# The eighth v tile in the context pair's slot, and the mixing's bias row two slots later

## The chip, the cores and the metric

The kernel runs on the 8 cores of one Trainium2 chip. Each core computes one of the 8 batch entries by itself; there is no exchange between cores. The metric is the device time of the slowest core, in microseconds.

## The reference, cut to what matters

```python
zc = project(ctx, sh_c, sc_c, norm_g, w_in[:, :1024])        # 256 context rows, only columns xa
xc_c = short_conv(zc, conv_w, conv_b)
_, hf_c, hb_c = rglru_bidir(xc_c, zeros, zeros, *lru_p)       # final context states
zx = project(x, sh_x, sc_x, norm_g, w_in)                     # RMSNorm, modulate, 2048 x 5120
xa, ga, u, v, gb = split_proj(zx)                             # 1024 columns each
y_l, _, _ = rglru_bidir(short_conv(xa, conv_w, conv_b), hf_c, hb_c, *lru_p)
vn = layernorm(gelu(v)) * ln_g + ln_b                         # over all 1024 columns
mixed = einsum('gpq,bnqgc->bnpgc', w_s, vn) + b_s             # chunks of 128 positions, 8 groups
y_s = gelu(u) * mixed
x = x + g_x * (concat(y_l * silu(ga), y_s * silu(gb)) @ w_out)
return rmsnorm(x, final_g)
```

The layer norm of v needs a whole row of v (all 1024 columns), so the kernel computes all of v ahead of the rest. The mixing is linear, so `ln_b` and `b_s` are folded into one row of biases, `Bt`: the row sums of `w_s`, times `ln_b`, plus `b_s`.

## The kernel before

The program is written as five instruction streams, one for each engine, in the order of the code; engines meet only through semaphores. It has three parts: nine slots in which tokens are normalised, transposed and projected to v; a loop over 8 heads (gates, scans, mixing); and the output projection.

**The nine slots.** A slot `s_` brings in two tiles of 128 tokens. Eight slots are the pairs of x, slot 4 (`CSLOT`) is the context pair, for which no v is computed. A pair passes through these steps:
- SP loads its two tiles into `xin` (`tile_in`, six buffers; a load waits until `xs` of the tile six before is done).
- ACT squares and sums each (`act_sq`, L489); DVE scales and adds eps (`dve_ms`, L719); POOL takes the power -0.5 (`pool_rstd`, L385); DVE scales the tile (`dve_xs`, L726, one instruction a tile, into three buffers `xs`).
- PE transposes the two tiles (`pe_tr`, L990, 16 instructions) into banks of PSUM, once ACT and DVE have emptied these of the slot before.
- ACT and DVE take four of the eight pieces each, modulate and store them in `xmT` (`act_xm`, L498; `dve_xm`, L733).
- PE computes two tiles of v, 16 matmuls of 512 columns each (`pe_v`, L910). `v0` and `v1` belong to slot 0, and so on.
- ACT applies GELU into `gv` (`act_v`, L420), DVE takes the layer norm's statistics (`dve_bn`: L704 twice, L706, L708), POOL the power -0.5 (`pool_vrs`, L404), DVE normalises into `V` (`dve_vhat`, L714).

Below, "transposes of slot k" is `pe_tr(k)`, which PE has one slot ahead of the v tiles of pair k; "statistics", "normalisation", "xs", "ms" and "xm" are the DVE steps named above.

PE's outputs in this part take turns on two pairs of PSUM banks (pairs 2 and 3) in the order of the list `fill`; the transposes have the others. `pe_free` waits until the former user of a pair is emptied: a v tile by its GELU, `Bt` by the last of its eight DVE instructions (`dve_bt`, L753), `xa` by DVE's convolution (L617). `xa` is the first head's projection, in three pieces, put into slots 5, 7 and 8; `Bt` needs two matmuls (L1030).

```python
            for x in mine:
                fill.append((2 + nf % 2, x))
                nf += 1
```

DVE, ACT and POOL run a slot's steps in an order written out by hand, in which the second tile of a pair comes in the next slot.

Of the kernel before, what the change touches and what calls it, by code (L numbers as in the profile page):

```python
# [34 lines left out]
def build_nc():  # L35
# [33 lines left out]
    with contextlib.ExitStack() as es:  # L69
# [20 lines left out]
        with contextlib.ExitStack() as s1:  # L90
# [54 lines left out]
        p_mk, p_mod, p_tr, p_v, p_gx, p_bt, p_xa, p_u, p_gb, p_ga, p_mix, p_gate, p_pt, p_o = [sem(n) for n in (  # L145
            "p_mk", "p_mod", "p_tr", "p_v", "p_gx", "p_bt", "p_xa", "p_u", "p_gb", "p_ga", "p_mix", "p_gate", "p_pt", "p_o")]
# [25 lines left out]
        def xpair(slot):  # L172
            return slot if slot < CSLOT else slot - 1

        fill = []
        nf = 0
        for s_ in range(9):
            mine = [] if s_ == CSLOT else [("v", 2 * xpair(s_), 0), ("v", 2 * xpair(s_) + 1, 0)]
            mine += {2: [("bt", 0, 0)], 5: [("xa", 0, 0)], 7: [("xa", 0, 1)], 8: [("xa", 0, 2), ("gx", 0, 0)]}.get(s_, [])
            for x in mine:  # L180
                fill.append((2 + nf % 2, x))
                nf += 1
# [128 lines left out]
        def pool_program(e):  # L311
            e.memset(ident, 0.0).then_inc(g_idz)
            e.wait_ge(g_idz, 1)
            e.affine_select(out=ident, in_=ident, pattern=[[-1, 128]], compare_op=ALU.not_equal,
                            fill=1.0, base=0, channel_multiplier=1).then_inc(g_ident)
            e.memset(ones_b, 1.0).then_inc(g_ones)
            e.memset(der[:, Q_NEGH:Q_NEGH + 1], -0.5).then_inc(g_negh)
            xm3 = k3(xmT[:], XP)
            e.memset(xm3[:, :, 0:1], 0.0).then_inc(g_pad)
            e.memset(xm3[:, :, 1 + C:X0], 0.0).then_inc(g_pad)  # L320
            e.memset(xm3[:, :, X0 + T:XP], 0.0).then_inc(g_pad)
            e.wait_ge(g_negh, 1)
            for t in range(4):
                pool_rstd(e, t)
            e.wait_ge(a_cast, 12)
            e.wait_ge(v_cast, 12)
            e.dma_start(out=wsTb[:], in_=wsT_d[:, :]).then_inc(d_ws, 16)
            load_slice(e, 0, 0, d_rx)
            for s_ in range(9):
                if s_ >= 1 and s_ - 1 != CSLOT:  # L330
                    pool_vrs(e, 2 * xpair(s_ - 1) + 1)
                if s_ <= 6:
                    pool_rstd(e, 2 * s_ + 4)
                    pool_rstd(e, 2 * s_ + 5)
                if s_ != CSLOT:
                    pool_vrs(e, 2 * xpair(s_))
                if s_ == 1:
                    load_slice(e, 1, 2048, d_ru)
                    load_wg(e, 0)
                if s_ == 2:  # L340
                    e.wait_ge(p_mod, 1)
                    e.dma_start(out=k3(adab[:], 1024), in_=adawv[:, :, 2048:3072]).then_inc(d_adg, 16)
                if s_ == 5:
                    load_slice(e, 3, 1024, d_rga)
                    load_slice(e, 2, 4096, d_rgb)
                    load_wg(e, 1)
            pool_vrs(e, 15)
            e.wait_ge(p_xa, 3)
            load_slice(e, 0, 128, d_rx)
            e.wait_ge(p_ga, 2)  # L350
            load_slice(e, 3, 1024 + 128, d_rga)
            e.wait_ge(p_gb, 2)
            load_slice(e, 2, 4096 + 128, d_rgb)
            e.wait_ge(p_u, 2)
            load_slice(e, 1, 2048 + 128, d_ru)
            for h in range(7):
                if h < 6:
                    e.wait_ge(p_gate, 12 * (h + 1))
                    load_wg(e, h + 2)
                    e.wait_ge(p_xa, 3 * (h + 2))  # L360
                    load_slice(e, 0, (h + 2) * 128, d_rx)
                    e.wait_ge(p_ga, 2 * (h + 2))
                    load_slice(e, 3, 1024 + (h + 2) * 128, d_rga)
                if h == 1:
                    e.dma_start(out=k3(W16[:, 4096:8192], 1024), in_=woutv[:, 8:12, :]).then_inc(d_wob[0], 16)
                if 2 <= h <= 4:
                    k0 = (12, 0, 4)[h - 2]
                    e.dma_start(out=k3(wo16_d[:, (h - 2) * 4096:(h - 1) * 4096], 1024), in_=woutv[:, k0:k0 + 4, :]).then_inc(d_wc[h - 2], 16)
                if h < 6:
                    e.wait_ge(p_gb, 2 * (h + 2))  # L370
                    load_slice(e, 2, 4096 + (h + 2) * 128, d_rgb)
                    e.wait_ge(p_u, 2 * (h + 2))
                    load_slice(e, 1, 2048 + (h + 2) * 128, d_ru)
                e.wait_ge(v_gg, 2 * h + 4)
                for i in range(2):
                    pool_sum(e, h, i)
                    pool_y(e, h, i)
            for tg in range(16):
                so = 64 + (tg % 4) * 4
                e.wait_ge(v_oms, tg + 1)  # L380
                e.tensor_tensor(out=st3[:, so + 2:so + 3], in0=st3[:, so + 1:so + 2], in1=der[:, Q_NEGH:Q_NEGH + 1], op=ALU.pow).then_inc(g_ors)
# [19 lines left out]
        def pool_vrs(e, n):  # L401
            so = (n % 4) * 16
            e.wait_ge(v_ve, n + 1)
            e.tensor_tensor(out=st3[:, so + 15:so + 16], in0=st3[:, so + 14:so + 15], in1=der[:, Q_NEGH:Q_NEGH + 1], op=ALU.pow).then_inc(g_vrs)  # L404
# [11 lines left out]
        def act_v(e, n):  # L416
            e.wait_ge(p_v, n + 1)
            if n >= 4:
                e.wait_ge(v_vh, n - 3)
            e.activation(out=gv[:, (n % 4) * D:(n % 4 + 1) * D], in_=pslice(fpair("v", n, 0), 1024), func=AF.Gelu_apprx_tanh).then_inc(a_gv)  # L420
# [103 lines left out]
        def act_program(e):  # L524
# [20 lines left out]
            act_xm(e, 1)  # L545
            act_wcast(e, 1, 1)
            for s_ in range(9):
                if s_ >= 1 and s_ - 1 != CSLOT:
                    act_v(e, 2 * xpair(s_ - 1) + 1)
                if s_ == 6:  # L550
                    e.wait_ge(d_conv, 32)
                    act_tap(e, 0, 0)
                if s_ == 8:
                    act_tap(e, 0, 1)
                if s_ <= 6:
                    act_sq(e, 2 * s_ + 4)
                    act_sq(e, 2 * s_ + 5)
                if 1 <= s_ <= 7:
                    act_xm(e, s_ + 1)
                if s_ != CSLOT:  # L560
                    act_v(e, 2 * xpair(s_))
            act_v(e, 15)
            act_tap(e, 0, 2)
            e.wait_ge(p_gx, 1)
# [192 lines left out]
        def dve_program(e):  # L757
# [40 lines left out]
            dve_xm(e, 1)  # L798
            dve_wcast(e, 1, 1)
            for s_ in range(9):  # L800
                if s_ >= 1 and s_ - 1 != CSLOT:
                    dve_bn(e, 2 * xpair(s_ - 1) + 1)
                    dve_vhat(e, 2 * xpair(s_ - 1))
                if s_ == 3:
                    dve_bt(e)
                if s_ == 6:
                    e.wait_ge(d_conv, 32)
                    dve_conv(e, 0, 0)
                if s_ == 8:
                    dve_conv(e, 0, 1)  # L810
                if s_ <= 6:
                    dve_ms(e, 2 * s_ + 4)
                    dve_ms(e, 2 * s_ + 5)
                if 1 <= s_ <= 7:
                    dve_xm(e, s_ + 1)
                if s_ <= 6:
                    dve_xs(e, 2 * s_ + 4)
                    dve_xs(e, 2 * s_ + 5)
                if s_ >= 1 and s_ - 1 != CSLOT:
                    dve_vhat(e, 2 * xpair(s_ - 1) + 1)  # L820
                if s_ != CSLOT:
                    dve_bn(e, 2 * xpair(s_))
            dve_bn(e, 15)
            dve_vhat(e, 14)
            dve_conv(e, 0, 2)
# [175 lines left out]
        def pe_program(e):  # L1001
# [14 lines left out]
            for s_ in range(1, 9):  # L1016
                if s_ <= 7:
                    pe_tr(e, s_ + 1)
                if s_ != CSLOT:
                    n = 2 * xpair(s_)  # L1020
                    pe_v(e, n, 0)
                    pe_v(e, n, 1).then_inc(p_v)
                    pe_v(e, n + 1, 0)
                    pe_v(e, n + 1, 1).then_inc(p_v)
                if s_ == 2:
                    c = pe_free(e, "bt", 0, 0)
                    e.wait_ge(d_ws, 16)
                    e.wait_ge(g_ones, 1)
                    for hf in range(2):
                        i = e.matmul(pslice(c + hf * 512, 512), lhsT=ones_b, rhs=wsTb[:, hf * 512:(hf + 1) * 512], start=True, stop=True)  # L1030
                    i.then_inc(p_bt)
                if s_ == 5:
                    e.wait_ge(g_pad, 3)
                    pe_xa(e, 0, 0)
                if s_ == 7:
                    pe_xa(e, 0, 1)
# [120 lines left out]
```

## Time and profile before

| | before |
|---|---|
| time, median of 3 runs | 572.17 us (571.61 to 572.26) |
| the profiled execution | 569.89 us |
| its span on the slowest core | 568.4 us (cores: 566.0 to 568.4) |
| busy: PE, DVE, ACT, POOL | 84%, 80%, 68%, 24% |
| chain that ended last | PE 65%, DVE 16%, issue 8%, DMA 6%, ACT 4% |

The span runs from the first to the last instruction of a core. A busy share is a mean over three parts with different limits; what the change touches is read from the timelines of the nine slots.

### The profile page before, as it was taken

What the parts mean: (1) busy time and instruction counts of PE and PEld (TensorE: products, weight loads), DVE (VectorE), ACT (ScalarE), POOL (GpSimd) and SP (SyncE); (2) the same over time, 40 slices, a digit from 0 to 9 for tenths busy, and PEclk for the clock granted to TensorE, in tenths of its full rate; (3) what the DMA queues carried; (4) which work ended last, traced back from release to release, by engine and by line L of the source; (5) the groups of instructions that cost most, each with busy time, mean ns of one, the idle gap of its engine ahead of it and who ended that gap; (6) DMA issues with size and microseconds to landing.
All of it is one profiled execution on the core that took longest, in us unless ns stands there. A gap on an engine that the chain in (4) does not pass through costs nothing.

```text
span 568.4 us, 7679 instructions; the slowest of 8 cores (566.0 to 568.4 us)
## 1 busy us (share of the span) xinstructions
PE 477.1 (84%) x2456; PEld 235.9 (41%) x2498; DVE 453.6 (80%) x455; ACT 386.0 (68%) x391; POOL 135.3 (24%) x135
## 2 busy tenths in 40 slices
PE   0136995998998998889989989979898899999992
PEld 0133554554444444344444443434443344444441
DVE  1234797687446999999999999999999978778784
ACT  2446775543389999989899899999898960212211
POOL 0001352221101117117145062071150320100101
PEclk9997898999998999998999999989999899999997
DMA  8999899520323432924844828716200692566642
GB/s 236 324 336 310 235 166 192 77 21 1 37 20 28 38 29 51 125 29 65 87 45 71 106 39 98 77 42 58 25 37 1 198 334 97 186 193 203 196 149 111
DMA packets 56199, 66.38 MB, mean 117 GB/s; under 512 B 40416, under 2 KB 40416, under 8 KB 54752
## 3 DMA queue, kind: packets, MB, share of 16 engines
q0 software_dynamic: 40800, 15.99, 27.5%
q1 hardware_dynamic: 15360, 49.89, 26.6%
q8 instruction: 21, 0.34, 0.3%
q14 instruction: 18, 0.15, 0.1%
HBM read 70.33 MB, written 14.68 MB: 150 GB/s over the span
## 4 chain that ended last, share of the span: by engine, by line
PE 65%; DVE 16%; issue 8%; DMA 6%; ACT 4%; DVEq 0%; SPq 0%; POOLq 0%; POOL 0%; ACTq 0%
PE ps L931 22%; PE ps L977 19%; PE ps L920 8%; PE ps L910 8%; DMA V<-ada_w 5%; PE ps L961 5%; DVE xc L617 5%; PE ps L990 2%; DVE ps L690 2%; DVE ti L630 2%; ACT ti L457 2%; DMA xmT<-wo 1%; DVE st L704 1%; DVE gub L685 1%; DVE V L697 1%
## 5 line engine op out<-in xcount | busy, mean ns | idle before, releaser
L931 PE MATMUL ps<-xmT,wr 128*128 128x512 bf16 x752 | 172.5, 378 | 5.2 <-ACT ti L457 4.2
L931 PEld LDWEIGHTS ps<-xmT,wr 128*128 128x128 bf16 x768 | 73.6, 97 | 94.8 <-issue 9.9
L920 PE MATMUL ps<-xmT,wr 128*128 128x388 bf16 x384 | 72.2, 348 | 19.2 <-DVE V L697 19.2
L617 DVE SCALAR_TENSOR_TENSOR xc<-ps,par,xc 128x770 f32<-128x770 f32 x72 | 72.1, 1017 | 5.0
L910 PE MATMUL ps<-W,xmT 128*128 128x512 bf16 x248 | 60.9, 403 | 11.2 <-ACT W L510 8.6
L306 POOL DMA_DIRECT2D wr<-w_in x32 | 31.6, 987 | 159.6 <-PE ps L931 148.0
L920 PEld LDWEIGHTS ps<-xmT,wr 128*128 128x128 bf16 x384 | 38.9, 102 | 50.1 <-issue 26.5
L630 DVE SCALAR_TENSOR_TENSOR ti<-ti,xc 128x2307 f32<-128x2307 f32 x16 | 40.2, 2548 | 11.1 <-ACT ti L457 11.1
L391 POOL TENSOR_TENSOR ti<-ti 128x1024 f32<-128x1024 f32 x14 | 33.1, 2365 | 57.2 <-DVE gub L685 57.2
L910 PEld LDWEIGHTS ps<-W,xmT 128*128 128x128 bf16 x256 | 26.2, 103 | 43.2 <-issue 18.4
L961 PE MATMUL ps<-xcb,wg 128*128 128x512 bf16 (+1 forms) x153 | 39.9, 357 | 5.0 <-ACT W L436 2.8
L636 DVE TENSOR_TENSOR ti<-ti,tr 128x2307 f32<-128x2307 f32 x16 | 40.4, 2562 | 3.8 <-ACT tr L482 3.8
L457 ACT ACTIVATE tr<-ps,der 128x1024 f32<-128x1024 f32 (+1 forms) x48 | 40.5, 909 | 0.0
L457 ACT ACTIVATE ti<-ps,der 128x1024 f32<-128x1024 f32 (+1 forms) x48 | 39.8, 911 | 0.0
L607 ACT ACTIVATE gub<-tr 128x1024 f32<-128x1024 f32 x8 | 8.5, 1057 | 45.9 <-DVE tr L874 45.9
L475 ACT ACTIVATE tr<-tr,der 128x2307 f32<-128x2307 f32 x16 | 37.0, 2312 | 1.5
L977 PE MATMUL ps<-xmT,V 128*128 128x512 bf16 x119 | 34.9, 392 | 3.1 <-DMA xmT<-wo 2.5
L467 ACT ACTIVATE a<-tr,der 128x2307 f32<-128x2307 f32 x16 | 36.9, 2306 | 0.1
L645 DVE TENSOR_TENSOR_SCAN ti<-a,ti 128x2048 f32<-128x2048 f32 x8 | 35.9, 4484 | 0.8
L420 ACT ACTIVATE gv<-ps 128x1024 f32<-128x1024 f32 x16 | 16.4, 1025 | 27.2 <-PE ps L910 27.0
L482 ACT ACTIVATE tr<-tr 128x2307 f32<-128x2307 f32 x16 | 33.3, 2120 | 0.1
L977 PE MATMUL ps<-xmT 128*128 128x512 bf16 x128 | 32.8, 379 | 0.0
(109 smaller groups left out, 745.4 us busy)
## 6 DMA issues: line engine op xcount, KB each, us to landing
V<-ada_w SPq DMA_DIRECT2D x8, 1024.0 KB, 14.2
xin<-x SPq DMA_DIRECT2D x16, 512.0 KB, 12.6
wr<-w_in POOLq DMA_DIRECT2D x32, 256.0 KB, 6.2
out<-tr SPq DMA_DIRECT2D x16, 512.0 KB, 3.6
V<-w_in SPq DMA_DIRECT2D x4, 1024.0 KB, 14.0
gub<-x SPq DMA_DIRECT2D x8, 512.0 KB, 4.6
a<-x SPq DMA_DIRECT2D x8, 512.0 KB, 4.8
yspill<-ystg SPq DMA_DIRECT2D x12, 256.0 KB, 2.0
```

The costliest lines, as they stand in the source:

```text
L457: e.activation(out=dst[:, c0:c1], in_=pslice(fpair("g", h, j), c1 - c0), func=AF.Tanh, scale=0.5, bias=der[:, hbo + col:hbo + col + 1]).th ...
L467: e.activation(out=a[:, 0:NV], in_=tr[:, 0:NV], func=AF.Exp, scale=der[:, Q_CH + col:Q_CH + col + 1], bias=der[:, Q_CH + col:Q_CH + col + ...
L475: e.activation(out=tr[:, 0:NV], in_=tr[:, 0:NV], func=AF.Exp, scale=der[:, Q_CL + col:Q_CL + col + 1], bias=der[:, Q_CL + col:Q_CL + col + ...
L617: e.scalar_tensor_tensor(out=xcp, in0=src[:, :, tp:tp + 385], scalar=par[:, P_CW + h * 4 + tp:P_CW + h * 4 + tp + 1], in1=xcp, op0=ALU.mul ...
L630: e.scalar_tensor_tensor(out=ti[:, 0:NV], in0=ti[:, 0:NV], scalar=1.0, in1=xc[:, 0:NV], op0=ALU.add, op1=ALU.mult).then_inc(v_w)
L636: e.tensor_tensor(out=ti[:, 0:NV], in0=ti[:, 0:NV], in1=trs[s % 2][:, 0:NV], op=ALU.mult).then_inc(v_u)
L645: e.tensor_tensor_scan(out=ti[:, XO:NV], data0=a[:, XO:NV], data1=ti[:, XO:NV], initial=ti[:, C - 1:C], op0=ALU.mult, op1=ALU.add).then_in ...
L910: i = e.matmul(pslice(c + hf * 512, 512), lhsT=xmT[:, k * XP + o:k * XP + o + 128], rhs=W16[:, k * 1024 + hf * 512:k * 1024 + (hf + 1) * 5 ...
L920: m = e.matmul(pslice(c + b * 512, 388), lhsT=wr[:, k * 128:(k + 1) * 128], rhs=xmT[:, k * XP + o:k * XP + o + 388], start=(k == 0), stop= ...
L931: m = e.matmul(pslice(c + b * 512, 512), lhsT=wr[:, slot * 1024 + k * 128:slot * 1024 + (k + 1) * 128], rhs=xmT[:, k * XP + o:k * XP + o + ...
L961: m = e.matmul(pslice(c + q0 - c0, q1 - q0), lhsT=wg2[:, wo:wo + 128], rhs=xcb[:, q0:q1], start=True, stop=True)
L977: m = e.matmul(pslice(c + hf * 512, 512), lhsT=lt, rhs=wo[:, hf * 512:(hf + 1) * 512], start=(first and kc == kcs[0]), stop=(last and kc = ...
```

## The change

The v tiles are given to slots by a table, `VT`. Slots 0 to 2 and 5 to 8 hold two as before; slot 3 holds `v6` alone, and the context pair's slot 4, which held none, holds `v7`. The two `Bt` matmuls move from the end of slot 2 to the end of slot 4 on PE, and DVE's eight `Bt` instructions from slot 3 to slot 5. In `fill`, `Bt` now stands between `v7` and `v8`, so that its pair of banks goes to `v9`, where it went to `v7`.

```diff
+        VT = ((0, 1), (2, 3), (4, 5), (6,), (7,), (8, 9), (10, 11), (12, 13), (14, 15))
...
-            mine = [] if s_ == CSLOT else [("v", 2 * xpair(s_), 0), ("v", 2 * xpair(s_) + 1, 0)]
-            mine += {2: [("bt", 0, 0)], 5: [("xa", 0, 0)], 7: [("xa", 0, 1)], 8: [("xa", 0, 2), ("gx", 0, 0)]}.get(s_, [])
+            mine = [("v", n, 0) for n in VT[s_]]
+            mine += {4: [("bt", 0, 0)], 5: [("xa", 0, 0)], 7: [("xa", 0, 1)], 8: [("xa", 0, 2), ("gx", 0, 0)]}.get(s_, [])
...
-                if s_ >= 1 and s_ - 1 != CSLOT:
-                    pool_vrs(e, 2 * xpair(s_ - 1) + 1)
+                if s_ >= 1 and len(VT[s_ - 1]) == 2:
+                    pool_vrs(e, VT[s_ - 1][1])
...
-                if s_ != CSLOT:
-                    pool_vrs(e, 2 * xpair(s_))
+                pool_vrs(e, VT[s_][0])
...
-                if s_ >= 1 and s_ - 1 != CSLOT:
-                    act_v(e, 2 * xpair(s_ - 1) + 1)
+                if s_ >= 1 and len(VT[s_ - 1]) == 2:
+                    act_v(e, VT[s_ - 1][1])
...
-                if s_ >= 1 and s_ - 1 != CSLOT:
-                    dve_bn(e, 2 * xpair(s_ - 1) + 1)
-                    dve_vhat(e, 2 * xpair(s_ - 1))
-                if s_ == 3:
+                if s_ >= 1:
+                    if len(VT[s_ - 1]) == 2:
+                        dve_bn(e, VT[s_ - 1][1])
+                    dve_vhat(e, VT[s_ - 1][0])
+                if s_ == 5:
                     dve_bt(e)
...
-                if s_ >= 1 and s_ - 1 != CSLOT:
-                    dve_vhat(e, 2 * xpair(s_ - 1) + 1)
-                if s_ != CSLOT:
-                    dve_bn(e, 2 * xpair(s_))
+                if s_ >= 1 and len(VT[s_ - 1]) == 2:
+                    dve_vhat(e, VT[s_ - 1][1])
+                dve_bn(e, VT[s_][0])
...
-                if s_ != CSLOT:
-                    n = 2 * xpair(s_)
+                for n in VT[s_]:
                     pe_v(e, n, 0)
                     pe_v(e, n, 1).then_inc(p_v)
-                    pe_v(e, n + 1, 0)
-                    pe_v(e, n + 1, 1).then_inc(p_v)
-                if s_ == 2:
+                if s_ == 4:
```

On PE, from the transposes of slot 3 to the first `xa`, before (L990 are transposes, 16 to a slot; L910 the v tiles, 16 to a tile; L1030 the two `Bt` matmuls; L920 `xa`):

```order
L990 MATMUL ps<-ystg,xs 128x128 x16
L910 MATMUL ps<-W,xmT 128x512 x32
L1030 MATMUL ps<-wsTb,ystg 128x512 x2
L990 MATMUL ps<-ystg,xs 128x128 x16
L910 MATMUL ps<-W,xmT 128x512 x32
L990 MATMUL ps<-ystg,xs 128x128 x32
L910 MATMUL ps<-W,xmT 128x512 x32
L920 MATMUL ps<-xmT,wr 128x388 x16
```

The same stretch of PE in the changed kernel, where `Bt` has L1027:

```order
L990 MATMUL ps<-ystg,xs 128x128 x16
L910 MATMUL ps<-W,xmT 128x512 x32
L990 MATMUL ps<-ystg,xs 128x128 x16
L910 MATMUL ps<-W,xmT 128x512 x16
L990 MATMUL ps<-ystg,xs 128x128 x16
L910 MATMUL ps<-W,xmT 128x512 x16
L1027 MATMUL ps<-wsTb,ystg 128x512 x2
L990 MATMUL ps<-ystg,xs 128x128 x16
L910 MATMUL ps<-W,xmT 128x512 x32
L920 MATMUL ps<-xmT,wr 128x388 x16
```

The 32 transposes of slots 5 and 6, which stood in a row, now have `v7` and `Bt` between them.

On DVE, from the normalisation of `v4` on, before (L714 normalisation, L753 `Bt`, L719 ms, L733 xm, L726 xs, L704 to L708 statistics):

```order
L714 TENSOR_SCALAR V<-gv,st 128x8x128
L753 SCALAR_TENSOR_TENSOR Bt<-ps,par,gub 128x128 x8
L719 TENSOR_SCALAR ystg<-ystg 128x1 x2
L733 TENSOR_SCALAR xmT<-ps,der 128x256 x4
L726 TENSOR_SCALAR xs<-xin,ystg 128x1024 x2
L714 TENSOR_SCALAR V<-gv,st 128x8x128
L704 BN_STATS st<-gv 128x6 x2
L706 BN_AGGR st<-st 128x2
L708 TENSOR_SCALAR st<-st 128x1
L704 BN_STATS st<-gv 128x6 x2
L706 BN_AGGR st<-st 128x2
L708 TENSOR_SCALAR st<-st 128x1
```

And in the changed kernel from the statistics of `v6` to `Bt`:

```order
L704 BN_STATS st<-gv 128x6 x2
L706 BN_AGGR st<-st 128x2
L708 TENSOR_SCALAR st<-st 128x1
L714 TENSOR_SCALAR V<-gv,st 128x8x128
L719 TENSOR_SCALAR ystg<-ystg 128x1 x2
L733 TENSOR_SCALAR xmT<-ps,der 128x256 x4
L726 TENSOR_SCALAR xs<-xin,ystg 128x1024 x2
L704 BN_STATS st<-gv 128x6 x2
L706 BN_AGGR st<-st 128x2
L708 TENSOR_SCALAR st<-st 128x1
L714 TENSOR_SCALAR V<-gv,st 128x8x128
L753 SCALAR_TENSOR_TENSOR Bt<-ps,par,gub 128x128 x8
```

`Bt` stands behind the ms, xm and xs of two more slots; the statistics of `v6` and of `v7` are each followed at once by that tile's own normalisation, where before the second tile's statistics stood between.

## Rows read from the trace of the kernel before

**Rows 1.** Spans and granted clocks by core.

```profile
core 2: 568.2 us, clock 0.971
...
core 4: 568.4 us, clock 0.964
```

**Rows 2.** Timeline of PE, 60 to 165 us: start, us, instructions [idle before <-releaser].

```profile
78.20 0.59 PE L1030 MATMUL ps<-wsTb,ystg 128*128 128x512 bf16 x2
78.63 1.91 PE L990 MATMUL ps<-ystg,xs 128*128 128x128 f32 x16
80.38 3.62 PE L910 MATMUL ps<-W,xmT 128*128 128x512 bf16 x15
84.69 3.61 PE L910 MATMUL ps<-W,xmT 128*128 128x512 bf16 x16 [0.70 <-DVE Bt L753]
88.14 1.91 PE L990 MATMUL ps<-ystg,xs 128*128 128x128 f32 x16
95.60 3.65 PE L990 MATMUL ps<-ystg,xs 128*128 128x128 f32 x16 [5.55 <-DVE xs L726]
99.47 7.65 PE L910 MATMUL ps<-W,xmT 128*128 128x512 bf16 x31 [0.22 <-issue]
106.95 2.80 PE L920 MATMUL ps<-xmT,wr 128*128 128x388 bf16 x16
109.59 1.91 PE L990 MATMUL ps<-ystg,xs 128*128 128x128 f32 x16
...
134.51 3.61 PE L910 MATMUL ps<-W,xmT 128*128 128x512 bf16 x16 [1.37 <-DVE xc L617]
```

**Rows 3.** Windows of 1 us: busy time by engine, PEclk, DMA share, GB/s.

```profile
95.00:96.00 1.00, 0.40 (x2) 0.43 (x3) 1.00 (x3) 0.86 (x2) 0.00 (x0) 0.50 0.91 205
```

**Rows 4.** Timeline of DVE, 60 to 165 us, same columns.

```profile
81.45 0.81 DVE L714 TENSOR_SCALAR V<-gv,st 128x1024 bf16<-128x1024 f32 x1
82.18 2.15 DVE L753 SCALAR_TENSOR_TENSOR Bt<-ps,par,gub 128x128 f32<-128x128 f32 x8
84.25 0.20 DVE L719 TENSOR_SCALAR ystg<-ystg 128x1 f32<-128x1 f32 x2
...
86.18 1.41 DVE L726 TENSOR_SCALAR xs<-xin,ystg 128x1024 f32<-128x1024 f32 x2
...
88.22 1.28 DVE L704 BATCH_NORM_STATS2 st<-gv 128x6 f32<-128x512 f32 x2
...
89.92 0.15 DVE L708 TENSOR_SCALAR st<-st 128x1 f32<-128x1 f32 x1
90.02 1.29 DVE L704 BATCH_NORM_STATS2 st<-gv 128x6 f32<-128x512 f32 x2
...
94.50 1.41 DVE L726 TENSOR_SCALAR xs<-xin,ystg 128x1024 f32<-128x1024 f32 x2
```

**Rows 5.** Timeline of DVE, 20 to 60 us: a round trip to POOL.

```profile
45.46 0.15 DVE L719 TENSOR_SCALAR ystg<-ystg 128x1 f32<-128x1 f32 x1 [1.39 <-ACT ystg L489]
46.42 0.75 DVE L726 TENSOR_SCALAR xs<-xin,ystg 128x1024 f32<-128x1024 f32 x1 [0.80 <-POOL ystg L385]
```

**Rows 6.** Timeline of ACT, 60 to 165 us: the GELU of tile 6.

```profile
84.14 1.02 ACT L420 ACTIVATE gv<-ps 128x1024 f32<-128x1024 f32 x1 [0.51 <-PE ps L910]
```

**Rows 7.** DMA issues of SP's queue, 87 to 89 us: KB each, us to landing.

```profile
xin<-x SPq DMA_DIRECT2D x2, 512.0 KB, 11.2
```

**Rows 8.** Timeline of POOL, 60 to 165 us.

```profile
92.03 1.03 POOL L404 TENSOR_TENSOR st<-st,der 128x1 f32<-128x1 f32 x1 [1.26 <-DVE st L708]
```

**Rows 9.** Timeline of PE on core 2, 60 to 150 us.

```profile
94.89 3.63 PE L990 MATMUL ps<-ystg,xs 128*128 128x128 f32 x16 [5.56 <-DVE xs L726]
...
107.91 1.91 PE L990 MATMUL ps<-ystg,xs 128*128 128x128 f32 x16
```

**Rows 10.** Timeline of PE, 165 to 330 us: waits in the head loop.

```profile
178.97 4.47 PE L920 MATMUL ps<-xmT,wr 128*128 128x388 bf16 x16 [2.61 <-DVE V L697]
...
218.20 2.80 PE L920 MATMUL ps<-xmT,wr 128*128 128x388 bf16 x16 [2.62 <-DVE V L697]
```

More of the change, by code:

```diff
@@ L559, in act_program @@
                     act_xm(e, s_ + 1)
-                if s_ != CSLOT:
-                    act_v(e, 2 * xpair(s_))
+                act_v(e, VT[s_][0])
             act_v(e, 15)
@@ L1018, in pe_program @@
                     pe_tr(e, s_ + 1)
-                if s_ != CSLOT:
-                    n = 2 * xpair(s_)
+                for n in VT[s_]:
                     pe_v(e, n, 0)
                     pe_v(e, n, 1).then_inc(p_v)
-                    pe_v(e, n + 1, 0)
-                    pe_v(e, n + 1, 1).then_inc(p_v)
-                if s_ == 2:
+                if s_ == 4:
                     c = pe_free(e, "bt", 0, 0)
```

## The prediction

> **What bounds the kernel now.** I read the table of cores first: core 4 is the slowest at 568.4 us, core 2 stands 0.2 behind it [rows 1]. The profiled execution took 569.89 us, so 1.49 us lie outside the span; the median of the three timed runs is 572.17, 2.28 us more. Sums are made against the span, and what they save is taken off the median. About 0.2% (1.1 us) is what a measurement of this kernel can tell from no change.
>
> The change touches only the stretch of the nine slots, about 60 to 142 us of core 4. So next I read PE's timeline there, for the idle times in brackets [rows 2]. A full slot is one group of transposes (1.75 us from start to start, 78.63 to 80.38) and two tiles v (3.45 us each, 84.69 to 88.14). Three waits stand out: 0.70 us ahead of v7 for the bias rows Bt; 5.55 us ahead of the transposes of slot 6, for the scaled rows xs of DVE; 1.37 us ahead of v15. Behind the long wait PE also runs slowly: those transposes take 3.65 us where the others take 1.91, v8 and v9 together 7.48 (99.47 to 106.95) where two tiles need 6.90. In that stretch the granted clock is 0.50, the level of 1.2 GHz [rows 3]. From the start of the transposes of slot 6 to that of slot 7 (109.59) pass 13.99 us.
>
> What PE waits for stands in DVE's timeline [rows 4]: no row there has a bracket, so DVE is full from 81.45 to the xs at 94.50, and PE's 5.55 us are DVE's backlog. Slots 3 and 4 gave DVE the eight Bt instructions and two sets of statistics, while PE had only transposes in slot 4.
>
> **The change, step by step, on core 4.** No instruction is added or removed; each lane's order changes. DVE's pieces, from start to start [rows 4]: a normalisation 0.73 (81.45 to 82.18); Bt 2.07 (to 84.25); the two ms and four xm 1.93 (84.25 to 86.18); two xs 1.31 (86.18 to 88.22 is 2.04, less a normalisation); statistics of a tile 1.80 (88.22 to 90.02), their last instruction 1.70 after the first (89.92). PE starts transposes 1.10 us after the first xs (94.50 to 95.60), and the tile that waits for Bt 2.51 after its start (82.18 to 84.69) [rows 2, 4].
>
> A new wait comes with it. With one tile in slots 3 and 4, DVE goes from the statistics of v6 straight to its normalisation, and the same for v7; POOL must take the root between. Before, another tile's statistics stood there. The nearest row is a round trip of the same kind: 0.96 us from DVE's instruction (45.46) to the dependent one (46.42) [rows 5]. The normalisation thus starts 1.70 + 0.96 = 2.66 after the statistics began, not 1.80: 0.86 us per tile, twice. Behind it on DVE stand ms, xm and xs, for which PE waits.
>
> DVE after, from 81.45: normalisation of v4 to 82.18; ms, xm of slot 4 to 84.11; xs of slot 5 to 85.42; normalisation of v5 to 86.15; statistics of v6, POOL, its normalisation from 88.81 to 89.54; ms, xm of slot 5 to 91.47; xs of slot 6 to 92.78; statistics of v7 and POOL to 95.44; its normalisation to 96.17; then Bt. PE may start v9, which now takes Bt's pair of banks, at 96.17 + 2.51 = 98.68.
>
> PE after: transposes of slot 4 at 78.20, where the Bt matmuls stood [rows 2]; v6 from 79.95 to 83.40; transposes of slot 5 at 84.11 + 1.10 = 85.21; v7 from 86.96 to 90.41; the Bt matmuls (0.43) to 90.84; transposes of slot 6 at 91.47 + 1.10 = 92.57, to 94.32; v8 to 97.77. Then v9 waits 0.91 us for Bt, runs from 98.68 to 102.13, the first xa (2.64, 106.95 to 109.59) to 104.77, where the transposes of slot 7 start. Before: 109.59. **Core 4 gains 4.82 us**: 3.03 because the xs of slot 6 comes at 91.47 in place of 94.50 (Bt 2.07 and v7's statistics 1.80 leave, one POOL trip of 0.86 comes), and 1.79 because the stretch from the transposes of slot 6 to those of slot 7 is 12.20 long and not 13.99 (full clock, less the wait for Bt).
>
> What must hold beside it. ACT's GELU starts 3.76 us after a tile does (80.38 to 84.14) and takes 1.02 [rows 2, 6]: v6 is ready at 84.73, needed at 86.15; v7 at 91.74, needed at 92.78. The transposes of slot 5 end at 86.96, DVE wants them at 89.54. The x tiles of the last slot are issued when the xs of slot 5 is done, 2.07 us earlier than before, and land 11.2 us later, near 96 [rows 7]; ACT comes to them after the first xa, past 102. Of the other DMAs none is made to wait for more; the weight slices on POOL's queue stand behind the root of v8, which comes earlier too. Later stages wait on engines' counts alone, so they move with it. Bt costs nothing later: its first reader comes in the head loop.
>
> Bounds of the POOL trip, which no row shows for this operand: 0 more if something hid it, which moves v9 1.72 us forward (then PE would be ready at about the same time: 97.77 - 0.86); at most one further POOL operation ahead in its queue, 1.03 us [rows 8], twice 2.06 back. I take 0.96, the row nearest to it, an operation of the same shape with DVE at rest. Core 4's gain lies between 2.8 and 6.5.
>
> The other cores differ in how far PE was ahead of DVE. DVE's part is the same, so the new stretch is 12.20 there too. On core 2 the old one was 13.02 (94.89 to 107.91) [rows 9], so it gains 3.03 + 0.82 = 3.85 and ends at 568.2 - 3.85 = 564.35, behind core 4's 563.58 [rows 1]. The slowest core therefore improves by 568.4 - 564.35 = 4.05, with the bounds 1.8 to 5.6 on core 2's count. 572.17 - 4.1 = **568.1 us**.
>
> One rule speaks against this. Before, one long pause brings the clock down; the pause of 1.37 us did not, v15 ran its 16 matmuls in 3.61 as v7 did behind 0.70 [rows 2]. Pauses of 2.61 and 2.62 us in the head loop were followed once by slow matmuls (4.47) and once by fast (2.80) [rows 10]. After the change one pause of 5.55 becomes three, of 1.81, 1.73 and 0.91, nearer to the harmless ones. The Trainium skill, "TensorE: Matmul & The Clock Gate", section "A second HAM failure mode: psum-queue depth-cycling", tells of a kernel whose many small idles between groups of matmuls, while it cycled through PSUM banks, made the clock swing between the two levels, so that bursts paid for the warm-up again. By that rule the stretch would keep or widen its slow part; by the rows it goes. I go by the rows and keep the rule as rivals.
>
> **Rivals.** (a) *The clock falls once more, at the pause of 1.73.* Then the transposes, v8, v9 and xa take 13.99 as they did, and hide the wait for Bt; 3.03 of the gain stay: 569.1. For it: the pauses of 2.62 that went either way. Against: 1.37 did not.
> (b) *The clock stays down through all three pauses, slower.* From 85.21 PE has transposes 1.75, v7 3.45, Bt 0.43, transposes 1.75, v8 and v9 6.90, xa 2.64: 16.92 us. At half clock they take 33.84 and the transposes of slot 7 start at 119.05, 9.46 us later than before: 581.6. It decides from the point where 4.82 + 0.91 = 5.7 us of the work behind the transposes of slot 6 run at half clock.
> (c) *The gain is given back.* If the last x tiles landed 10 us later than that row says [rows 7], ACT's squares of slot 8 would start where they did, and nothing is won: 572.2. The same if the change did less to the order than its table says, but PE's and DVE's rows show both moves.
> (d) *The POOL trip is hidden or the other cores profit as core 4 does*: up to 5.6 to 6.5 us, 566.
>
> **How the numbers follow.** Forecast 0.74 (gain 2.8 to 5.3 on the slowest core); (a) 0.10; (b) 0.03; (c) 0.06; (d) 0.07. The range 566.4 to 570.3 reaches from the bound of the hidden trip (5.6) to that of the long one (1.8), holds (a), and leaves out (b), (c) and the end of (d). Faster by over 0.2%: 0.74 + 0.10 + 0.07 = 0.91; same 0.06; slower 0.03.
>
> **What would show it.** On core 4 of the changed kernel: PE pauses of about 1.8, 1.7 and 0.9 us in place of 0.70 and 5.55; the last released by Bt; two DVE idles of about 0.8 behind POOL, ahead of the normalisations of v6 and v7; transposes of slot 6 in 1.91 and not 3.65; from them to those of slot 7 12.2 us on every core. It is wrong if the clock reads 0.50 there, if v7's GELU keeps DVE waiting, or if a wait grows behind 105 us.

## The result

The changed kernel takes 568.48 us (median of 6 runs, 568.09 to 569.03), the kernel before 572.21 beside it: ratio 0.994, interval [0.9926, 0.9953]. Run again beside the experiments it came to 0.9921 [0.9908, 0.9934]. The forecast was 568.1, faster.

PE's timeline of core 4 in the changed kernel, in the columns of [rows 2]:

```profile
77.69 1.91 PE L990 MATMUL ps<-ystg,xs 128*128 128x128 f32 x16
...
84.71 1.94 PE L990 MATMUL ps<-ystg,xs 128*128 128x128 f32 x16 [1.66 <-DVE xs L726]
...
89.94 0.59 PE L1027 MATMUL ps<-wsTb,ystg 128*128 128x512 bf16 x2
92.06 1.94 PE L990 MATMUL ps<-ystg,xs 128*128 128x128 f32 x16 [1.53 <-DVE xs L726]
...
98.18 3.61 PE L910 MATMUL ps<-W,xmT 128*128 128x512 bf16 x16 [0.72 <-DVE Bt L753]
...
104.27 1.91 PE L990 MATMUL ps<-ystg,xs 128*128 128x128 f32 x16
```

The one wait of 5.55 us and the slow transposes behind it are gone. Three short waits stand in their place, and the transposes of slot 6 take 1.94. I call *the stretch* what passes from the end of v5 on PE to the transposes of slot 7: it was 109.59 - 78.20 = 31.39 [rows 2] and is 104.27 - 77.69 = 26.58. What follows it, up to the matmuls for the output gate's row, is called *the rest*; it is 31.0 us in both.

DVE of the same core:

```profile
80.94 0.81 DVE L714 TENSOR_SCALAR V<-gv,st 128x1024 bf16<-128x1024 f32 x1
...
88.30 0.81 DVE L714 TENSOR_SCALAR V<-gv,st 128x1024 bf16<-128x1024 f32 x1 [0.80 <-POOL st L405]
...
90.96 1.41 DVE L726 TENSOR_SCALAR xs<-xin,ystg 128x1024 f32<-128x1024 f32 x2
92.28 1.28 DVE L704 BATCH_NORM_STATS2 st<-gv 128x6 f32<-128x512 f32 x2
...
94.93 0.81 DVE L714 TENSOR_SCALAR V<-gv,st 128x1024 bf16<-128x1024 f32 x1 [0.80 <-POOL st L405]
95.66 2.15 DVE L753 SCALAR_TENSOR_TENSOR Bt<-ps,par,gub 128x128 f32<-128x128 f32 x8
```

DVE starts this part 0.51 us earlier than the trace of before did (80.94 for 81.45 [rows 4]); with that taken off, the prediction had the xs of slot 6 at 90.96 and Bt at 95.66. Both stand there, and both POOL trips idle DVE for 0.80.

Not every core looks like this. Core 1 of the changed kernel, PE:

```profile
76.82 1.91 PE L990 MATMUL ps<-ystg,xs 128*128 128x128 f32 x16
84.99 3.44 PE L990 MATMUL ps<-ystg,xs 128*128 128x128 f32 x16 [2.81 <-DVE xs L726]
...
92.35 1.94 PE L990 MATMUL ps<-ystg,xs 128*128 128x128 f32 x16
99.06 3.61 PE L910 MATMUL ps<-W,xmT 128*128 128x512 bf16 x16 [1.32 <-DVE Bt L753]
105.15 1.91 PE L990 MATMUL ps<-ystg,xs 128*128 128x128 f32 x16
```

There PE was further ahead of DVE, the first wait is 2.81 us, the transposes behind it take 3.44, and the stretch is 28.33. The granted clock reads 0.50 from 85 to 88 us of this core, in the columns of [rows 3]:

```profile
86.00:87.00 1.00, 1.00 (x7) 1.00 (x6) 1.00 (x3) 0.00 (x0) 0.00 (x0) 0.50 1.13 193
```

Core 2 has 28.02 behind a wait of 2.31, core 7 has 26.90 behind one of 1.98 and no slow transposes; the other five have 26.58 or 26.59. Below, a core's *lag* is what passes from its transposes of slot 4 to those of slot 5 beyond the 7.02 us of core 4; on core 1 that is 84.99 - 76.82 - 7.02 = 1.15.

### The profile page after: what moved, and what is told of

Its sections match the earlier page's. It is cut to its first block, busy times and chain, and to the rows that moved or that the text cites. A ratio compares the mean times of both kernels' runs of the same rounds, so it can differ in the third digit from the quotient of the medians.

```text
span 567.1 us, 7721 instructions; the slowest of 8 cores (563.8 to 567.1 us)
## 1 busy us (share of the span) xinstructions
PE 477.8 (84%) x2498; PEld 233.9 (41%) x2498; DVE 453.4 (80%) x455; ACT 386.2 (68%) x391; POOL 133.6 (24%) x135
## 3 DMA queue, kind: packets, MB, share of 16 engines
q1 hardware_dynamic: 15360, 49.89, 26.4%
## 4 chain that ended last, share of the span: by engine, by line
PE 64%; DVE 16%; issue 7%; DMA 7%; ACT 4%; DVEq 0%; POOL 0%; SPq 0%; POOLq 0%; ACTq 0%
PE ps L931 22%; PE ps L977 19%; PE ps L910 8%; PE ps L920 7%; DMA V<-ada_w 6%; PE ps L961 5%; DVE xc L617 5%; DVE ti L630 3%; DVE ps L690 2%; PE ps L990 2%; ACT ti L458 2%; DVE gub L685 1%; DMA xmT<-wo 1%; DVE V L697 1%; ACT gub L429 1%
## 5 line engine op out<-in xcount | busy, mean ns | idle before, releaser
L931 PE MATMUL ps<-xmT,wr 128*128 128x512 bf16 x768 | 174.7, 378 | 4.3 <-ACT ti L458 4.3
L920 PE MATMUL ps<-xmT,wr 128*128 128x388 bf16 x384 | 72.1, 347 | 19.7 <-DVE V L697 19.7
L910 PE MATMUL ps<-W,xmT 128*128 128x512 bf16 x256 | 61.5, 399 | 10.3 <-ACT W L511 8.2
L308 POOL DMA_DIRECT2D wr<-w_in x32 | 30.1, 942 | 159.8 <-PE ps L931 149.9
L920 PEld LDWEIGHTS ps<-xmT,wr 128*128 128x128 bf16 x384 | 38.8, 102 | 50.4 <-issue 26.9
L392 POOL TENSOR_TENSOR ti<-ti 128x1024 f32<-128x1024 f32 x14 | 33.1, 2364 | 57.8 <-DVE gub L685 57.8
L910 PEld LDWEIGHTS ps<-W,xmT 128*128 128x128 bf16 x256 | 25.9, 102 | 42.3 <-issue 17.4
L977 PE MATMUL ps<-xmT,V 128*128 128x512 bf16 x128 | 36.8, 395 | 2.4 <-DMA xmT<-wo 2.4
L997 PE MATMUL ps<-ystg,adab 128*128 128x2 bf16 x128 | 4.6, 165 | 34.4 <-ACT adab L506 34.4
L421 ACT ACTIVATE gv<-ps 128x1024 f32<-128x1024 f32 x16 | 16.4, 1025 | 24.6 <-PE ps L910 24.4
```

Of the source, the lines that this page charges most:

```text
L910: i = e.matmul(pslice(c + hf * 512, 512), lhsT=xmT[:, k * XP + o:k * XP + o + 128], rhs=W16[:, k * 1024 + hf * 512:k * 1024 + (hf + 1) * 5 ...
L920: m = e.matmul(pslice(c + b * 512, 388), lhsT=wr[:, k * 128:(k + 1) * 128], rhs=xmT[:, k * XP + o:k * XP + o + 388], start=(k == 0), stop= ...
L931: m = e.matmul(pslice(c + b * 512, 512), lhsT=wr[:, slot * 1024 + k * 128:slot * 1024 + (k + 1) * 128], rhs=xmT[:, k * XP + o:k * XP + o + ...
L977: m = e.matmul(pslice(c + hf * 512, 512), lhsT=lt, rhs=wo[:, hf * 512:(hf + 1) * 512], start=(first and kc == kcs[0]), stop=(last and kc = ...
```

## The experiments

All were timed beside the kernel before, whose median was 570.9 to 571.2 there. The stretches and rests are those of the cores of one profile each.

| kernel | median us | ratio and interval | stretch by core | rest |
|---|---|---|---|---|
| before (beside the change's first runs) | 572.21 | 1 | 31.3 to 31.5 | 31.0 |
| Bt later alone | 569.18 | 0.9964 [0.9951, 0.9978] | seven 28.7, one 30.4 | 31.0 |
| v7 moved alone | 568.36 | 0.9951 [0.9934, 0.9969] | five 27.8 to 28.1, three 29.0 | 31.0 |
| the change, again | 566.95 | 0.9921 [0.9908, 0.9934] | four 26.6, four 28.2 | 31.0 |
| POOL trips hidden | 565.23 | 0.9898 [0.9878, 0.9918] | one 24.4, seven 26.4 to 26.9 | 31.6 |
| before, pause filled | 569.05 | 0.9960 [0.9947, 0.9973] | 28.7 to 29.8 | 31.0 |
| trips hidden, first pause filled | 565.00 | 0.9893 [0.9881, 0.9906] | 24.4 to 25.3 | 31.6 |
| the change, first pause filled | 566.61 | 0.9920 [0.9908, 0.9933] | 26.6 to 27.4 | 31.0 |
| xs first in slots 3 to 6 | 566.87 | 0.9923 [0.9910, 0.9936] | 22.2 to 23.6 | 33.1 to 34.8 |
| and second convolution first | 562.98 | 0.9863 [0.9846, 0.9879] | 23.0 to 23.4 | 31.3 |

**Bt later alone.** To the kernel before, in `fill`, on DVE and on PE:

```diff
-            mine += {2: [("bt", 0, 0)], 5: [("xa", 0, 0)], 7: [("xa", 0, 1)], 8: [("xa", 0, 2), ("gx", 0, 0)]}.get(s_, [])
+            mine += {4: [("bt", 0, 0)], 5: [("xa", 0, 0)], 7: [("xa", 0, 1)], 8: [("xa", 0, 2), ("gx", 0, 0)]}.get(s_, [])
...
-                if s_ == 3:
+                if s_ == 5:
                     dve_bt(e)
...
-                if s_ == 2:
+                if s_ == 4:
                     c = pe_free(e, "bt", 0, 0)
```

> The kernel before with the bias row alone made two slots later on PE and DVE; v6 and v7 both stay in slot 3. Measured on a core from the end of v5 on PE (before: first Bt matmul, 78.20) to the transposes of slot 7 (109.59): 31.4 us before, 26.6 in the changed kernel. Theory (two parts add up: Bt's 2.07 us leave DVE's road to the xs of slot 6, v7's statistics leave it too, and the long pause that brings the clock down goes only when both do): DVE reaches the xs of slot 6 at about 92.7, PE still pauses 4.7 us ahead of the transposes of slot 6 and these still run at half clock (3.65), so the stretch is about 29.6 and the time 1.8 us below before (ratio 0.997). Rival (the bias row is the whole of it): the stretch is about 26.6 and the time as in the changed kernel (0.994). Rival (Bt only moves on to stand ahead of v9): stretch 31.4, ratio 1.000.

Core 0, PE, from the transposes of slot 4 to those of slot 7:

```profile
78.30 1.91 PE L990 MATMUL ps<-ystg,xs 128*128 128x128 f32 x16
86.96 1.91 PE L990 MATMUL ps<-ystg,xs 128*128 128x128 f32 x16
93.97 2.96 PE L990 MATMUL ps<-ystg,xs 128*128 128x128 f32 x16 [4.68 <-DVE xs L726]
106.97 1.91 PE L990 MATMUL ps<-ystg,xs 128*128 128x128 f32 x16
```

The xs came 1.7 us earlier, as worked out, and the wait is 4.68. The slow part behind it is shorter than I gave it: 12.9 to 13.0 us to the transposes of slot 7 on seven cores in place of 13.99, so the stretch is 28.7 where I expected 29.6. Bt is neither the whole gain nor without one.

**v7 moved alone.** The changed kernel with those three numbers put back to 2, 3 and 2.

> The changed kernel with the bias row back in its old slots (PE slot 2, DVE slot 3); v7 alone in slot 4. Theory: Bt's 2.07 us stand ahead of the xs of slot 5 again, so PE pauses about 3.3 us ahead of the transposes of slot 5 and about 2.2 ahead of those of slot 6, and v9 waits for nothing. With the clock full after both, the stretch from the end of v5 to the transposes of slot 7 is 27.7 us, the time 3.7 below before (0.9935); with one fall of the clock, 28.7 to 29.4, 2.0 to 2.7 below (0.9955). Rival (v7's move brings nothing without the later Bt): 31.4, ratio 1.000.

Core 0, PE:

```profile
86.69 3.50 PE L990 MATMUL ps<-ystg,xs 128*128 128x128 f32 x16 [3.29 <-DVE xs L726]
94.05 1.94 PE L990 MATMUL ps<-ystg,xs 128*128 128x128 f32 x16 [0.29 <-issue]
105.37 1.91 PE L990 MATMUL ps<-ystg,xs 128*128 128x128 f32 x16
```

Each part alone takes 2.7 and 3.6 us off a core's stretch, together 4.8: they share what they remove, since the one long wait can go only once. Here the clock fell behind the first wait on all cores: the transposes of slot 5 took 3.3 to 3.7 us, and on core 0 the granted clock was 0.50 from 87 to 90 us. Where that wait was 3.3 to 3.6 the fall cost nothing, as the slow work only used up the wait of 2.2 us that I had expected ahead of the transposes of slot 6 (0.29 is left on core 0); where it was 3.9 to 4.1 it did cost (29.0).

**The pause of the kernel before, filled.** On PE, behind the transposes of slot 5 that stand in slot 4:

```diff
+                if s_ == CSLOT:
+                    c = pe_free(e, "v", 8, 0)
+                    for k in range(22):
+                        e.matmul(pslice(c, 512), lhsT=xmT[:, X0:X0 + 128], rhs=W16[:, 0:512], start=True, stop=True)
```

> The kernel before with 22 extra matmuls of 512 columns (about 4.7 us) in the 5.55 us pause of PE ahead of the transposes of slot 6, written to the banks that v8 overwrites; their results are used by nothing. Theory (the slow transposes and v8 are the clock's answer to the pause): the transposes start where they did, take 1.91 and not 3.65, and from them to those of slot 7 pass 11.3 us in place of 13.0 to 14.0; the time falls by 1.7 to 2.7 us (ratio 0.996). Rival (they are slow for another reason: PSUM banks taking turns, or transfers beside them): 3.65 and 13.0 to 14.0 stay, ratio 1.000; if the fillers hold the transposes back, slower.

Core 0, PE:

```profile
88.49 1.91 PE L990 MATMUL ps<-ystg,xs 128*128 128x128 f32 x16
90.24 4.91 PE L1028 MATMUL ps<-W,xmT 128*128 128x512 bf16 x22
95.95 1.94 PE L990 MATMUL ps<-ystg,xs 128*128 128x128 f32 x16 [0.80 <-DVE xs L726]
97.72 7.07 PE L910 MATMUL ps<-W,xmT 128*128 128x512 bf16 x32
...
107.27 1.91 PE L990 MATMUL ps<-ystg,xs 128*128 128x128 f32 x16
```

The same wait for DVE ends at the same place (17.41 us after the end of v5, 17.40 on core 4 of before), but the transposes take 1.94, and 11.3 us pass to those of slot 7 on every core. The granted clock is 1.00 where it was 0.50 before [rows 3]:

```profile
96.00:97.00 1.00, 1.00 (x10) 1.00 (x11) 1.00 (x4) 0.21 (x2) 0.00 (x0) 1.00 1.12 199
```

So the slow 13.0 to 14.1 were the clock's, and the clock's part of the old loss was 1.7 to 2.8 us. The Trainium skill, "TensorE: Matmul & The Clock Gate", section "HAM oscillation — how this bites in real kernels", advises, for a loop whose waits for DMA let the clock fall, to do more of the matmuls ahead of each wait so that PE stays warm, at the full clock. This run agrees, even with work that nobody needs: 22 matmuls in the pause kept the clock at 1.00.

**The change again, and with its first pause filled.** The edit is the same with 7 matmuls behind v6, into the banks of v7.

> The changed kernel itself, beside the next three. In its first profile six cores needed 26.6 to 26.9 us from the end of v5 on PE to the transposes of slot 7, and two, where PE stood further ahead of DVE and the pause ahead of the transposes of slot 5 was 2.3 and 2.8 us in place of 1.7, needed 28.0 and 28.3. Theory: 26.6 plus what the first pause is longer than 1.66, plus up to 1 us where the transposes of slot 5 run over 2.4 us; ratio 0.994 of before. Rival (the gain of its first runs was in part the spread between cores' starts): ratio 0.997 or more.

> The changed kernel with the same 7 extra matmuls behind v6 and no other edit. Theory: cores whose first pause is 1.7 keep their 26.6 us, so the road over DVE and Bt is what bounds them and not the clock; cores with a longer pause lose the slow transposes of slot 5 and come to 26.6 plus their lag (27.2 to 27.7 in place of 28.0 to 28.3). Time as the changed kernel or up to 0.8 us less (ratio 0.993 to 0.994). Rival (the clock still costs something on all cores behind the short pauses): under 26 us on all.

The repeated change on core 4, DVE:

```profile
88.53 0.81 DVE L714 TENSOR_SCALAR V<-gv,st 128x1024 bf16<-128x1024 f32 x1 [0.80 <-POOL st L405]
...
93.28 1.29 DVE L704 BATCH_NORM_STATS2 st<-gv 128x6 f32<-128x512 f32 x2 [0.68 <-ACT gv L421]
...
95.94 0.81 DVE L714 TENSOR_SCALAR V<-gv,st 128x1024 bf16<-128x1024 f32 x1 [0.80 <-POOL st L405]
96.67 2.15 DVE L753 SCALAR_TENSOR_TENSOR Bt<-ps,par,gub 128x128 f32<-128x128 f32 x8
```

This core's PE waited 2.50 us ahead of the transposes of slot 5 and ran them in 3.21. So v7 and its GELU came late, v7's statistics waited 0.68 for them, and Bt and v9 moved with them: stretch 28.20. With the pause filled, core 0:

```profile
76.61 1.91 PE L990 MATMUL ps<-ystg,xs 128*128 128x128 f32 x16
84.49 1.94 PE L990 MATMUL ps<-ystg,xs 128*128 128x128 f32 x16 [1.00 <-DVE xs L726]
91.84 1.94 PE L990 MATMUL ps<-ystg,xs 128*128 128x128 f32 x16 [1.53 <-DVE xs L726]
97.96 3.61 PE L910 MATMUL ps<-W,xmT 128*128 128x512 bf16 x16 [0.73 <-DVE Bt L753]
104.05 1.91 PE L990 MATMUL ps<-ystg,xs 128*128 128x128 f32 x16
```

This core lags by as much (7.88 us from the transposes of slot 4 to those of slot 5, 7.86 on the core above), its transposes take 1.94, and its stretch is 27.44. The clock costs the lagging cores 0.8 us (28.20 for 27.44); what else they have beyond 26.6 is their lag. Cores without lag keep 26.6: there DVE and Bt are the bound. In time the fillers changed nothing that shows.

**POOL trips hidden.** To the changed kernel, on DVE; the normalisation of a lone tile goes behind the xs:

```diff
                     if len(VT[s_ - 1]) == 2:
                         dve_bn(e, VT[s_ - 1][1])
-                    dve_vhat(e, VT[s_ - 1][0])
+                        dve_vhat(e, VT[s_ - 1][0])
...
-                if s_ >= 1 and len(VT[s_ - 1]) == 2:
-                    dve_vhat(e, VT[s_ - 1][1])
+                if s_ >= 1:
+                    dve_vhat(e, VT[s_ - 1][-1])
```

> The changed kernel, but in slots 4 and 5 DVE normalises the lone tile of the slot before (v6, v7) behind the xs and not ahead of the ms, so that POOL's root is taken while DVE does ms, xm and xs; Bt then comes right behind the statistics of v7. Theory (the two POOL trips of 0.86 and the two normalisations of 0.73 stand on the road to the xs of slot 6 and to Bt): both idles of 0.80 go, the pause ahead of the transposes of slot 6 and the wait for Bt shrink to under 0.3, and the stretch from the end of v5 to the transposes of slot 7 is about 24.1 us in place of 26.6: 2.4 us faster than the changed kernel, 0.990 of before. Rival (PE or ACT bounds the stretch, the trips were slack): 26.6, as the changed kernel, 0.994. Rival (the later normalisations hold back GELU or statistics of later tiles and the gain is given back by slot 8): stretch 24.1, but the head loop starts as in the changed kernel.

The time came as the theory said, but not by its road: the stretch came near the 24.1 on one core only. Core 2, PE:

```profile
77.99 1.91 PE L990 MATMUL ps<-ystg,xs 128*128 128x128 f32 x16
85.04 1.94 PE L990 MATMUL ps<-ystg,xs 128*128 128x128 f32 x16 [1.69 <-DVE xs L726]
90.92 1.94 PE L990 MATMUL ps<-ystg,xs 128*128 128x128 f32 x16
102.43 1.91 PE L990 MATMUL ps<-ystg,xs 128*128 128x128 f32 x16
```

and core 4:

```profile
77.44 1.91 PE L990 MATMUL ps<-ystg,xs 128*128 128x128 f32 x16
85.33 3.33 PE L990 MATMUL ps<-ystg,xs 128*128 128x128 f32 x16 [2.52 <-DVE xs L726]
92.66 1.91 PE L990 MATMUL ps<-ystg,xs 128*128 128x128 f32 x16
104.24 1.91 PE L990 MATMUL ps<-ystg,xs 128*128 128x128 f32 x16
```

Both idles of 0.80 are gone. The stretch is 24.44 where the clock held and 26.80 where it fell (granted 0.50 from 86 to 89 us of core 4). There PE itself was late, and its transposes of slot 6 wait for nothing. The rest grew from 31.0 to 31.6, the second rival in part: 0.42 of it is a new wait of a v tile for DVE's first convolution. Stretch and rest together average 57.9 us over the cores, where the repeated change has 58.4, so most of the 1.7 us between the medians (565.23 and 566.95) comes from elsewhere; the last section says from where in part.

> The kernel with the normalisations of v6 and v7 behind the xs, and 7 extra matmuls of 512 columns (1.5 us) behind v6, in the pause ahead of the transposes of slot 5, into banks that v7 overwrites; nothing uses their results. Without the extra matmuls seven of eight cores had transposes of slot 5 of 2.4 to 3.4 us behind a pause of 2.1 to 2.7, and 26.4 to 26.9 us to the transposes of slot 7; the eighth, with a pause of 1.69, had 24.4. Theory (the fall of the clock at the first pause ate 2 us of what hiding the POOL trips gave): transposes of slot 5 in 1.9 on all cores, stretch 24.4 plus the core's lag of at most 1, ratio 0.987 to 0.988. Rival (the lag of DVE behind PE on those cores costs the 2 us, not the clock): transposes in 1.9 but the stretch stays at 26.4 to 26.9, ratio 0.990.

With that pause filled all cores run the transposes in 1.94 and have 24.4 to 25.3. Cores of equal lag (7.88 and 7.89 us from the transposes of slot 4 to those of slot 5) had 26.78 without the fillers and have 25.26 with them: the clock had eaten 1.5 us, not the 2 that I gave it.

What hiding the trips is worth shows best between the two filled kernels, which ran beside each other and where no clock fell: at equal lag the stretch is 24.40 for 26.59, and 25.26 for 27.44. That is 2.2 us, of which 0.6 goes into the rest, and the medians differ by 1.6 (565.00 and 566.61). The edit takes the two normalisations off the road together with the two trips, so the 2.2 us are for both.

Yet the time is that of the kernel without the fillers, 0.9893 to 0.9898. Between the slowest cores of the two profiles 1.5 us are won up to the output gate's matmuls (58.39 and 56.85) and 1.1 are lost behind them (427.87 and 428.93); part of the answer is in the last section.

**xs first, then also the second convolution first.** The core of the first edit is on DVE (`two` calls a step for both tiles of the slot); ACT's squares and POOL's powers are put in the same order:

```diff
+                if s_ in (3, 4, 5, 6):
+                    t = 2 * s_ + 4
+                    if s_ == 5:
+                        dve_bt(e)
+                        dve_bn(e, 7)
+                        dve_vhat(e, 6)
+                    if s_ == 6:
+                        e.wait_ge(d_conv, 32)
+                        dve_conv(e, 0, 0)
+                    two(dve_ms, t)
+                    dve_xm(e, s_ + 1)
+                    two(dve_xs, t)
+                    if s_ == 3:
+                        dve_bn(e, 5)
+                        dve_vhat(e, 4)
+                    if s_ == 4:
+                        dve_vhat(e, 5)
+                        dve_bn(e, 6)
...
```

The second kernel has besides:

```diff
+                if s_ == 8:
+                    dve_conv(e, 0, 1)
                 if s_ >= 1:
                     dve_bn(e, VT[s_ - 1][1])
                     dve_vhat(e, VT[s_ - 1][0])
-                if s_ == 8:
-                    dve_conv(e, 0, 1)
```

> The changed kernel with another order by hand in slots 3 to 6: DVE does ms, xm and xs ahead of the slot's statistics and normalisations (Bt, v7's statistics and v6's normalisation first in slot 5; the first convolution first in slot 6), ACT squares the tiles of slots 5 to 7 one step earlier, POOL's powers follow that order. No instruction is added. Theory (all of PE's waits up to the transposes of slot 7 are DVE's order, and DVE has room to catch up in slots 6 to 8): PE has no pause over 0.6 us before the transposes of slot 7, the stretch from the end of v5 is 22.1 to 22.8 us, the head loop starts 8.5 to 9.3 us earlier than before, ratio 0.984 to 0.985. Rival (DVE is the bound of the stage as a whole, and the backlog comes back as waits in slots 6 to 8 or ahead of the first gates): the stretch falls to 22 to 23 but what follows it, 31.0 us to the matmuls for the output gate's row, grows by 3 or more; ratio 0.990.

Core 0, PE: the three groups of transposes without a wait, then v15.

```profile
77.71 1.91 PE L1022 MATMUL ps<-ystg,xs 128*128 128x128 f32 x16
82.91 1.91 PE L1022 MATMUL ps<-ystg,xs 128*128 128x128 f32 x16
88.54 1.91 PE L1022 MATMUL ps<-ystg,xs 128*128 128x128 f32 x16
99.94 1.91 PE L1022 MATMUL ps<-ystg,xs 128*128 128x128 f32 x16
...
126.92 5.30 PE L942 MATMUL ps<-W,xmT 128*128 128x512 bf16 x16 [3.15 <-DVE xc L626]
```

The stretch fell to 22.2 here (22.2 to 23.6 over the cores), and the rival took most of it back: DVE's backlog stood ahead of the convolution that frees v15's banks. On every core v15 waited 3.14 or 3.15 us. On six the clock fell behind that wait (granted 0.50 from 129 to 131 us of core 0) and the rest is 34.6 to 34.8; on cores 3 and 6 it held, v15 took 3.61, and the rest is 33.1. So the backlog cost 2.1 us of the rest, and the clock another 1.7 where it fell.

> The kernel with ms, xm and xs first in slots 3 to 6, and in slot 8 the second convolution ahead of the statistics of v13 and the normalisation of v12 on DVE. The kernel without the last edit reached the transposes of slot 7 in 22.2 us from the end of v5 with no wait on PE, but then v15 waited 3.15 us for that convolution and ran at half clock (5.30), and the 31.0 us that follow became 34.8. Theory (only the place of the convolution in DVE's backlog gave the gain back, not DVE's total work): v15 waits 1.4 us as in the kernel before, runs in 3.6, the rest is 31.0 again, the whole from the end of v5 to the output gate's matmuls 53.2 us (before 62.4, the changed kernel 57.6), ratio 0.984. Rival (DVE's total work bounds the stage, so a wait comes back at the statistics, at the third convolution or ahead of the first gates): 56 to 57 to the output gate's matmuls, or the first head grows by 3, ratio 0.990 to 0.992.

Core 7, the slowest:

```profile
84.71 1.94 PE L1022 MATMUL ps<-ystg,xs 128*128 128x128 f32 x16 [0.42 <-DVE xs L735]
90.79 1.94 PE L1022 MATMUL ps<-ystg,xs 128*128 128x128 f32 x16 [0.26 <-issue]
...
127.50 3.61 PE L942 MATMUL ps<-W,xmT 128*128 128x512 bf16 x16 [1.37 <-DVE xc L626]
```

The place of one convolution was nearly the whole of it: v15 waits 1.37 again, the rest is 31.3, and from the end of v5 to the output gate's matmuls 54.3 to 54.7 us pass (62.3 to 62.5 before, 57.6 to 59.3 with the change). That is 1.1 to 1.5 more than the 53.2 that I gave it. 0.8 to 1.2 of this stand in the stretch, as I took core 0's 22.2, the shortest of eight, for all; 0.3 stand in the rest, and their cause is open. This is the fastest kernel: 562.98 us, 0.9863 where 0.984 was expected.

## Why the prediction was right, and where it missed

- *The long wait is DVE's backlog, and the two moved pieces shorten it.* Shown: the xs of slot 6 and Bt stand where the sum put them, and each move alone takes its part.
- *A POOL trip of 0.96, twice, new.* Shown: DVE idles 0.80 in both places, 0.95 us from the start of the statistics' last instruction to that of the normalisation. Hiding them, with the normalisations, shortens the stretch by 2.2 us at equal lag and full clock.
- *The slow transposes were the clock's.* Shown by filling the pause: granted clock 1.00 for 0.50, transposes 1.94 for 3.65. In the changed kernel, on core 4, the three pauses are 1.66, 1.53 and 0.72 for 1.81, 1.73 and 0.91; the places where they end agree to 0.01 us once the 0.51 is taken off. The bracket is shorter since it counts from the end of the last matmul.
- *12.2 us on every core* missed. It held on six cores (12.20 or 12.21); on cores 1 and 2 it was 12.80 and 12.99. The sum took v7's GELU to be ready 1.04 us before DVE needs it, from core 4, whose first pause is the shortest. On a lagging core that pause is 2.3 to 2.8, the transposes of slot 5 run slowly, and the 1.04 are gone. DVE waits 0.50 and 0.69 us for that GELU on these two cores, which the prediction had named as a sign of being wrong. This is rival (a), at another pause than I gave it, for 0.6 us on core 1 and 0.8 on core 2. The rule that the prediction weighed, of the Trainium skill, "TensorE: Matmul & The Clock Gate", section "A second HAM failure mode: psum-queue depth-cycling", has the clock swing between its two levels where PE is often idle between groups of matmuls. The trace shows a fall on two of eight cores only, once each, behind a pause of 2.31 or 2.81 us; the stretch got shorter on all.
- *The slowest core sets the gain, 4.1.* The size is near (3.7, and 4.2 in the repeat), but the way to it is only half borne out. Core 2's lag was priced rightly: its stretch before was 31.28, less the forecast 3.85 is 27.43, and a core of the filled kernel with the same lag (0.86 us) and a full clock showed 27.44. But which core is slowest hangs on when a core enters the slots: core 5 was the slowest with 567.1 us and a stretch of 26.59, as it began at 80.84, where the others began at 76.8 to 79.2. That spread is outside the change, and I left it out of the sum. Between the two profiles the slowest core's span fell by only 1.3 us (568.4 to 567.1), while the medians fell by 3.7, so that the total came this near is in part luck. (The range's lower end should also read 572.17 - 5.6 = 566.6 and not 566.4.)
- *Nothing is given back later.* Shown for this change up to the output gate's matmuls: the rest is 31.0 us on all cores.

## What to carry to other kernels

When one engine waits for another's backlog, write down the order of the late engine from its row starts. Here the moved instructions stood within 0.01 us of their forecast places on the traced core, while the larger reorderings missed by 0.3 to 1.5 us even where the clock held. A value that goes to a third engine and back must be counted as soon as nothing stands between. Do the sum on the core with the least slack too, since a wait that is harmless on the traced core may bring down TensorE's clock on its neighbour (1.66 us on core 4, 2.81 on core 1). After a gain look for the next consumer of the late engine: here its backlog, pushed out of slots 3 to 6, came back in slot 8, and the place of one convolution was worth 0.6% of the time.

## What the runs showed that was not expected

In the head loop the wait ahead of the third xa piece was 2.6 to 3.05 us, and the 16 matmuls behind it took 2.8 us or 4.1 to 4.5, which differed between cores and between runs of nearly the same program. The last such wait of core 1 in the repeated change, then in the kernel with the trips hidden:

```profile
406.54 4.47 PE L920 MATMUL ps<-xmT,wr 128*128 128x388 bf16 x16 [3.05 <-DVE V L697]
```

```profile
406.91 2.79 PE L920 MATMUL ps<-xmT,wr 128*128 128x388 bf16 x16 [2.68 <-DVE V L697]
```

The granted clock is 0.50 from 407 to 410 us in the first and 1.00 in the second. From these rows to the end pass 562.5 - 406.54 = 155.96 us and 562.1 - 406.91 = 155.19. On all cores of these two profiles and of the one with trips hidden and the pause filled, it is 155.2 to 155.5 us where these last matmuls were fast and 155.9 to 157.1 where they were slow. They were slow on all eight cores of the repeated change, on one with the trips hidden and on six with the pause filled too. So some 0.8 us at the end go with a state of the clock that an earlier edit only happens to shift; why it falls behind one such wait and not behind another of the same length is not shown. A comparison of two kernels that differ by less than that needs the stretch itself, not only the time.
